# Summing the four channel tiles of the convolution on GpSimd, ahead of one product with ones, in stage 3 of a hybrid layer

## The chip, the cores and the metric

The kernel runs on one core of a Trainium2 chip. The metric is the device time of one execution in microseconds (us), lower is better; three runs of the kernel before gave a median of 2404.4 us (2403.93 to 2405.28).

## The reference

The program is one layer of a hybrid backbone for 256 context tokens and 2048 latent tokens of 1024 channels: a gated linear attention in parallel with a Conformer convolution, one output projection, and a mixture of 16 experts. What the change touches is the LayerNorm of the convolution over its 512 channels, which is taken before the output projection:

```
def _layernorm(x, g, b):
    xc = xf - jnp.mean(xf, axis=-1, keepdims=True)
    y = xc * lax.rsqrt(jnp.mean(xc * xc, axis=-1, keepdims=True) + EPS)
    return y * g + b
u = jax.nn.silu(_layernorm(u, conv_ln_g, conv_ln_b))
out = jnp.einsum('btc,cd->btd', jnp.concatenate([o, u], axis=-1), w_out)
```

Channels lie on the 128 partitions, so that the mean over 512 channels is a sum over four tiles of 128 partitions each. The attention output o of the same stage is the part within a chunk, computed earlier, plus the product of the decayed queries with the state that enters each chunk.

## The kernel before, in words

The kernel is written by hand: each engine has its own program, in order, and engines meet at counting semaphores. Nothing reorders the work at run time. Five stages follow one another. Stage 2 computes projections, convolution and attention per block and parks its results in DRAM. Stage 3 reads them back. Stages 4 and 5 route the tokens and run the experts.

Stage 3 goes over five blocks: block 0 with 256 context tokens (2 tiles of 128) and blocks 1 to 4 with 512 latent tokens (4 tiles each). While TensorE multiplies block m by the output projection (`out_half`, three products per 128 channels, 24 products to a half), it prepares block m+1, which the code calls `prep`. Where it matters here, each engine's order in `stage3(m)` is:

- TensorE (lines 2015 to 2065): the first tile of block m; `row_T(g0 - 1)` (line 1970: eight transposes of the row tile finished last, into banks 4 and 5); `conv_mean(prep)` (line 1914: ones times each of the four convolution tiles, into bank 6); `router(g0 - 1)` (line 1979), which needs ScalarE's eviction of those transposes (line 1139); `inter(prep, (0,))` (line 1904: head 0 times the states, into bank 7); half of an `out_half`; `inter(prep, (1,))`, into bank 6, after `centre` has read the means from it; then the rest.
- `inter` waits for `r_bs`: all eight columns of the backward state of block `prep`, a recurrence that VectorE runs in `back_states` (line 2609: four small instructions per column, 32 per block, each with two inputs in SBUF).
- VectorE, in order: `back_states(prep, ...)`, the copy of the carry (line 2619), `centre(prep)` (line 2625: four instructions that subtract the mean, after `r_me`), `logit_rows(g0 - 1)`, `add_inter`, the residual of the next tile.
- ScalarE: the eviction (line 1139), then `conv_squares(prep)` (line 1073, after `centre`), then the statistics of the next tile.
- GpSimd (lines 1507 to 1517): per block the low halves of the concatenated input (`cat_lo`, line 1454, an elementwise subtraction of 128x512 values), and behind those of block 1 the `routing_constants` of stage 4 (lines 1482 to 1505), a chain of 45 small instructions, each waiting for the one before.
- SyncE: `load_c(m)` (line 662) loads the four convolution tiles of block m once `cat_lo` of block m-1 is done; it counts up `r_c`.

The buffer `sq` holds four tiles of squares per block; `conv_squares` writes it, `sums` (line 1922) reads it and counts up `r_st`. The stage is followed by a serial routing phase and then by the experts, on which TensorE is busy nearly throughout.

Of the kernel before, what the change touches and what calls it, by code (L numbers as in the profile page):

```python
# [47 lines left out]
T3 = [TP] + [BT] * NBLK  # L48
# [50 lines left out]
def hybrid_layer(nc, x_prompt, x_sample, state_gla_fwd, state_gla_bwd, c, c_ctx, norm_mix_g, norm_ffn_g,  # L99
# [5 lines left out]
    ALU = mybir.AluOpType  # L105
# [3 lines left out]
    with ctx:  # L109
        def sb(name, shape, dt=f32):  # L110
            return ctx.enter_context(nc.sbuf_tensor(name, shape, dt))

        def sem(name):
            return ctx.enter_context(nc.semaphore(name))

        def sig(name, p, l=None, late=0):
            return Sig(sem(name), p, l, 0, late)
# [19 lines left out]
        ones = sb("ones", [128, 128])  # L137
# [45 lines left out]
        psum = [ctx.enter_context(nc.psum_tensor(f"bank{i}", [128, 512], f32)) for i in range(8)]  # L183
# [42 lines left out]
        def part(name, m, h):  # L226

            return W3[name][:, h * BT:h * BT + T3[m]]

        def cat_f(m):  # L230
            return W3["cat"].rearrange("p (k t) -> p k t", k=KC)[:, :, 0:T3[m]]
# [78 lines left out]
        def row_tile(t):  # L310
# [54 lines left out]
        s_pf, s_pb, s_pp = sig("s_pf", 2, 4), sig("s_pb", 2, 4), sig("s_pp", 4, 8)  # L365
# [8 lines left out]
        r_qS, r_o, r_r, r_c = sem("r_qS"), sem("r_o"), sem("r_r"), sem("r_c")  # L374
# [4 lines left out]
        r_in, r_o1, r_sq, r_me, r_xc, r_csq = (sem("r_in"), sem("r_o1"), sem("r_sq"), sem("r_me"), sem("r_xc"),  # L379
                                               sem("r_csq"))  # L380
        r_st, r_sr, r_rc, r_bc = sem("r_st"), sem("r_sr"), sem("r_rc"), sem("r_bc")
        r_or, r_on, r_cn, r_si = sem("r_or"), sem("r_on"), sem("r_cn"), sem("r_si")
        r_y, r_x2, r_ev, r_ro, r_lg = sem("r_y"), sem("r_x2"), sem("r_ev"), sem("r_ro"), sem("r_lg")
        r_T, r_hi, r_lo = s_uh.again(0), s_hhi.again(0), s_hlo.again(0)
        r_sh, r_sl = s_zt.again(0), s_z.again(0)
        r_lt, r_co = s_pf.again(0), s_pb.again(0)
        r_wo = [Sig(s_m1[i], 0, 0, 16) for i in range(3)]
        r_x = [s_xin[0].again(16, 32), s_xin[1].again(16, 32)]
        r_s2, r_r2, r_i2, r_xn, r_xT = (s_sq.again(2, 4), s_rt.again(2, 4), s_rstd.again(2, 4), s_xn.again(2, 4),
# [5 lines left out]
        def upto(eng, sig_, n):  # L395

            eng.wait_ge(sig_.sem, sig_.base + n)

        def piece(m, t, half):

            i = 2 * half + t if NT3[m] == 2 else (3 * half + t if t < 3 else 6 + half)
            return 2 * G3[m] + i + 1
# [115 lines left out]
        def wait_pos(eng, s, v):  # L518
            if isinstance(v, int) and v <= 0:
                return  # L520
            eng.wait_ge(s, v)
# [853 lines left out]
        def _(pool):  # L1375
# [76 lines left out]
            def cat_lo(m, t, half):  # L1452
                upto(pool, r_hi, piece(m, t, half))
                pool.tensor_tensor(cat_hl[:, 1, 4 * half:4 * half + 4, 128 * t:128 * t + 128],  # L1454
                                   cat_f(m)[:, 4 * half:4 * half + 4, 128 * t:128 * t + 128],
                                   cat_hl[:, 0, 4 * half:4 * half + 4, 128 * t:128 * t + 128].bitcast(f32),
                                   ALU.subtract).then_inc(r_lo.sem, 1)
# [16 lines left out]
            def routing_constants():  # L1474

                def chain(ins):
                    n_c[0] += 1
                    ins.then_inc(k_c, 1)
                    pool.wait_ge(k_c, n_c[0])
# [22 lines left out]
                for out, pattern, cm in ((iota_a[:, :], [[16, 16]], 0), (iota_b[:, :], [[1, 16]], 0),  # L1502
                                         (iota_p[:, :], [[1, CAPP]], 0), (lat_id[:, :], [[128, NL]], 1),
                                         (pr_id[:, :, :], [[128, 2], [0, 2]], 1)):
                    chain(pool.iota(out, pattern, base=0, channel_multiplier=cm, allow_small_or_imprecise_dtypes=True))

            for m in range(NBLK + 1):
                for half in range(2):
                    if m == 0:
                        final.wait(pool, s_conv if half == 0 else s_cstr, TAPS if half == 0 else s_cstr.l)  # L1510
                    for t in range(min(NT3[m], 3)):
                        cat_lo(m, t, half)
                if NT3[m] == 4:
                    cat_lo(m, 3, 0)
                    cat_lo(m, 3, 1)
                if m == 1:
                    routing_constants()
# [120 lines left out]
        def _(pe):  # L1638
# [252 lines left out]
            def inter(m, heads=range(H)):  # L1891
                T = T3[m]
                pe.wait_ge(r_qS, 48 * (m + 1))
                pe.wait_ge(r_bs, 2 * G3[m] + NC3[m])
                for h in heads:
                    if h == 0:
                        wait_pos(pe, r_on, 4 * m)
                    elif h == 1:
                        pe.wait_ge(r_xc, 4 * m + 4)
                    else:  # L1900
                        pe.wait_ge(r_o1, 4 * m + h - 1)
                    for cc in range(NC3[m]):
                        for v in (0, 64):
                            ins = pe.matmul(psum[7 - h % 2][v:v + 64, 64 * cc:64 * cc + 64],  # L1904
                                            S3[:, cc + 1, 128 * h + v:128 * h + v + 64],
                                            part("q", m, h)[:, 64 * cc:64 * cc + 64], start=True, stop=True)
                            if cc == NC3[m] - 1:
                                ins.then_inc(r_in, 1)

            def conv_mean(m):  # L1910
                pe.wait_ge(r_c, 16 * (m + 1))
                wait_pos(pe, r_cn, 4 * m)
                for ct in range(4):
                    last = pe.matmul(psum[6][:, 0:T3[m]], ones[:, :], cat_f(m)[:, 4 + ct, :], start=(ct == 0),  # L1914
                                     stop=(ct == 3))
                last.then_inc(r_me, 1)
# [27 lines left out]
            def out_half(g, q, k0=0, k1=KC):  # L1944
                m = M_OF[g]
                t = g - G3[m]
                if g >= 2 and k0 == 0:
                    pe.wait_ge(r_y, 2 * (g - 2) + q + 1)
                elif q == 0 and k0 == 0:
                    pe.wait_ge(r_gr, 4)  # L1950
                for k in range(k0, k1):
                    if g == 0 and q == 0:
                        pe.wait_ge(r_wl, k + 1)
                    if q == 0 and k % 4 == 0:
                        upto(pe, r_lo, piece(m, t, k // 4))
                    a = cat_hl[:, :, k, 128 * t:128 * t + 128]
                    last = three(psum[2 * (g % 2) + q][:, :], a[:, 0], a[:, 1], wo_hl[:, 0, k, 512 * q:512 * q + 512],
                                 wo_hl[:, 1, k, 512 * q:512 * q + 512], k == 0, k == KC - 1)
                if k1 == KC:
                    last.then_inc(r_T.sem, 1)  # L1960
# [55 lines left out]
            def stage3(m):  # L2016
                g0, prep = G3[m], m + 1 if m < NBLK else None
                out_half(g0, 0)
                if m > 1:
                    router(g0 - 2)  # L2020
                    out_half(g0, 1, 0, 4)
                    router_sum(g0 - 2)
                    out_half(g0, 1, 4, KC)
                else:
                    out_half(g0, 1)
                if m > 0:
                    row_T(g0 - 1)
                if prep is None:
                    last_tiles(g0)
                    return  # L2030
                conv_mean(prep)
                if m > 0:
                    router(g0 - 1)
                inter(prep, (0,))
                out_half(g0 + 1, 0, 0, 4)
                inter(prep, (1,))
                if m > 0:
                    router_sum(g0 - 1)
                out_half(g0 + 1, 0, 4, KC)
                inter(prep, (2, 3))  # L2040
                row_T(g0)
                if NT3[m] == 2:
                    out_half(g0 + 1, 1, 0, 4)
                    sums(prep)
                    out_half(g0 + 1, 1, 4, KC)
                    router(g0)
                    router_sum(g0)
                    spread(prep)
                    return
                out_half(g0 + 1, 1)  # L2050
                if m == 3:
                    prompt_turn(prep)
                router(g0)
                sums(prep)
                router_sum(g0)
                out_half(g0 + 2, 0)
                row_T(g0 + 1)
                if m == 3:
                    upto(pe, p_v, P_COPY)
                spread(prep, g0 + 2)  # L2060
                router(g0 + 1)
                out_half(g0 + 3, 0, 0, 4)
                router_sum(g0 + 1)
                out_half(g0 + 3, 0, 4, KC)
                out_half(g0 + 3, 1)
                row_T(g0 + 2)
# [49 lines left out]
            for m in range(NBLK + 1):  # L2116
                stage3(m)
# [1149 lines left out]
```

## Time and profile before

| | |
|---|---|
| median of three runs | 2404.4 us |
| span of the profiled execution | 2406.7 us |
| TensorE matmul busy | 2242.9 us (93%) |
| VectorE busy | 1667.3 us (69%) |
| ScalarE busy | 1194.0 us (50%) |
| GpSimd busy | 712.7 us (30%) |

The page gives busy times per engine over the whole span. Stage 3 lies between about 725 and 1070 us of it. All durations below are of the one profiled execution, whose span is 2.3 us above the median of the timed runs; the page shows no time of that execution outside its span. In the views a time is in us from the span's start, a bracket names the idle time of the engine ahead of an instruction and what ended it, and xN is a count of like instructions merged into one row.

### The profile page before, as it was taken

The numbers are of one execution on the slowest core, as the hardware profiler recorded it, in microseconds if no ns is written. First come the engines' busy times: TensorE is split into PE (matmuls) and PEld (weight loads), VectorE is DVE, ScalarE is ACT, GpSimd is POOL, SyncE is SP. The second block draws the span as 40 slices with busy tenths as digits, with TensorE's granted clock in tenths as the row PEclk, the third lists the DMA queues.
The fourth block names the chain that finished last, engine by engine and source line by source line (L and its number), as shares of the span: only waits on it lengthen the run. The fifth ranks groups of instructions, "written<-read, shape, count | busy, mean of one in ns | idle before, by whom it ended". The sixth has DMA issues, their size and how long they took to land.

```text
span 2406.7 us, 43831 instructions
## 1 busy us (share of the span) xinstructions
PE 2242.9 (93%) x16687; PEld 2055.1 (85%) x16687; DVE 1667.3 (69%) x2936; ACT 1194.0 (50%) x1935; POOL 712.7 (30%) x654
## 2 busy tenths in 40 slices
PE   3889999999996899975999999999999999999995
PEld 3877878788785677763999999999999999999995
DVE  1879979799788766667666655665566656666585
ACT  3766364553524454431545554555445554555574
POOL 1000000000001311101354455544554455534541
PEclk8989999999998999987999999999999999999998
DMA  6987576757747566355476677666775677666986
GB/s 225 370 319 220 200 251 229 263 193 250 236 145 264 158 210 193 106 176 139 149 206 185 193 198 213 188 185 197 197 211 180 179 212 198 199 192 179 299 250 245
DMA packets 291030, 505.80 MB, mean 210 GB/s; under 512 B 27713, under 2 KB 234302, under 8 KB 275296
## 3 DMA queue, kind: packets, MB, share of 16 engines
q1 hardware_dynamic: 251792, 377.81, 48.1%
q0 software_dynamic: 39120, 126.38, 19.4%
q8 instruction: 78, 1.28, 0.2%
q14 instruction: 40, 0.33, 0.0%
HBM read 405.61 MB, written 98.53 MB: 209 GB/s over the span
## 4 chain that ended last, share of the span: by engine, by line
PE 60%; DVE 5%; DMA 2%; issue 1%; ACT 1%; POOL 0%; SPq 0%; DVEq 0%; POOLq 0%; ACTq 0%
PE bank L1650 19%; PE bank L1652 19%; PE bank L1651 19%; DMA out_dram<-work_exp 1%; PE bank L1904 1%; DVE work_exp L2918 1%; DVE work_proj L2558 1%; PE bank L1970 1%; PE bank L1914 1%; PE bank L1922 1%; DVE work_exp L3181 1%; PE bank L1979 0%; POOL cat_hl L1454 0%; DMA work_exp<-x_rows 0%; DVE hl_exp L3097 0%
## 5 line engine op out<-in xcount | busy, mean ns | idle before, releaser
L1650 PE MATMUL bank<-act_hl_exp,hl_exp 128*128 128x288 f32 x3072 | 909.8, 296 | 11.5 <-DVE hl_exp L3097 7.5
L1651 PE MATMUL bank<-act_hl_exp,hl_exp 128*128 128x288 f32 x3072 | 907.5, 295 | 1.0 <-issue 0.8
L1652 PE MATMUL bank<-act_hl_exp,hl_exp 128*128 128x288 f32 x3072 | 905.7, 295 | 0.0
L1650 PEld LDWEIGHTS bank<-act_hl_exp,hl_exp 128*128 128x128 f32 x3072 | 577.2, 188 | 12.5 <-DVE hl_exp L3097 9.0
L1651 PEld LDWEIGHTS bank<-act_hl_exp,hl_exp 128*128 128x128 f32 x3072 | 578.1, 188 | 2.5 <-issue 2.5
L1652 PEld LDWEIGHTS bank<-act_hl_exp,hl_exp 128*128 128x128 f32 x3072 | 579.2, 189 | 0.2 <-issue 0.2
L3097 DVE TENSOR_TENSOR hl_exp<-work_exp,hl_exp 128x1024 fp32r<-128x1024 f32 x192 | 231.3, 1226 | 205.8 <-ACT hl_exp L1238 195.4
L3097 DVE TENSOR_TENSOR hl_exp<-raw_exp,hl_exp 128x1024 fp32r<-128x1024 f32 x192 | 231.4, 1221 | 196.5 <-ACT hl_exp L1238 176.7
L2558 DVE SCALAR_TENSOR_TENSOR work_proj<-work_proj,wcv 128x392 f32<-128x392 f32 (+12 forms) x600 | 338.8, 635 | 1.2
L1238 ACT ACTIVATE hl_exp<-work_exp 128x1024 fp32r<-128x1024 f32 x192 | 199.2, 1054 | 201.3 <-PE bank L1652 199.6
L1238 ACT ACTIVATE hl_exp<-raw_exp 128x1024 fp32r<-128x1024 f32 x192 | 198.6, 1053 | 163.8 <-PE bank L1652 135.4
L1588 POOL DMA_INDIRECT x_rows<-work_exp x135 | 247.5, 1833 | 60.3 <-issue 44.8
L1565 POOL TENSOR_TENSOR act_hl_exp<-work_exp,act_hl_exp 128x288 fp32r<-128x288 f32 x128 | 155.3, 1232 | 364.8 <-ACT act_hl_exp L1264 364.8
L1650 PE MATMUL bank<-act_hl_proj,hl_proj 128*128 128x512 f32 (+1 forms) x640 | 238.8, 373 | 6.4 <-DVE hl_proj L2385 6.4
L1652 PE MATMUL bank<-act_hl_proj,hl_proj 128*128 128x512 f32 (+1 forms) x640 | 234.4, 366 | 0.0
L1651 PE MATMUL bank<-act_hl_proj,hl_proj 128*128 128x512 f32 (+1 forms) x640 | 234.4, 366 | 0.0
L1427 POOL DMA_DIRECT2D hl_proj<-park_w x80 | 43.3, 542 | 601.0 <-PE bank L1652 507.6
L1553 POOL DMA_INDIRECT work_exp<-h_rows,work_exp x135 | 153.5, 1137 | 50.1 <-issue 38.3
L1249 ACT ACTIVATE work_exp<-work_exp 128x256 f32<-128x256 f32 x240 | 102.2, 496 | 90.3 <-DVE work_exp L3108 57.8
L1650 PEld LDWEIGHTS bank<-act_hl_proj,hl_proj 128*128 128x128 f32 x640 | 123.0, 192 | 27.3 <-issue 8.9
L1652 PEld LDWEIGHTS bank<-act_hl_proj,hl_proj 128*128 128x128 f32 x640 | 122.7, 192 | 19.3
L1651 PEld LDWEIGHTS bank<-act_hl_proj,hl_proj 128*128 128x128 f32 x640 | 123.0, 192 | 17.8
(408 smaller groups left out, 3314.3 us busy)
## 6 DMA issues: line engine op xcount, KB each, us to landing
hl_proj<-park_w POOLq DMA_DIRECT2D x80, 1024.0 KB, 6.1
raw_exp<-in_w_e_gate_dram SPq DMA_DIRECT2D x32, 1024.0 KB
raw_exp<-in_w_e_up_dram SPq DMA_DIRECT2D x32, 1024.0 KB
work_exp<-in_w_e_gate_dram SPq DMA_DIRECT2D x32, 1024.0 KB
work_exp<-in_w_e_up_dram SPq DMA_DIRECT2D x32, 1024.0 KB
raw_exp<-in_w_e_down_dram SPq DMA_DIRECT2D x32, 1024.0 KB
work_exp<-in_w_e_down_dram SPq DMA_DIRECT2D x32, 1024.0 KB
park_w<-hl_proj SPq DMA_DIRECT2D x8, 2048.0 KB, 12.2
```

The source lines that it names most:

```text
L1238: act.activation(half_out(j, q, 0, is_last(e)), half_in(src, j, q, is_last(e)), ACT.Copy).then_inc(s_hi, 1)
L1249: last = act.activation(h32e[:, k % 2, a:z], xT[:, k % 2, a:z], ACT.Identity, scale=A2q[:, cnd, k:k + 1], bias=sh2q[:, cnd, k:k + 1])
L1427: pool.dma_start(hl[:, j % 2, q], park_w[j, :, q]).then_inc(s_w[j % 2][q].sem, 16)
L1553: pool.indirect_dma_start(xg[:, b, :], None, h2_rows[:, :], bass.IndirectOffsetOnAxis(ap=ids_g[:, b:b + 1], axis=0)).then_inc(e_gat, 16)
L1565: pool.tensor_tensor(xe_hl[:, 1, k, :], h32e[:, k % 2, :], xe_hl[:, 0, k, :].bitcast(f32), ALU.subtract)\
L1588: pool.indirect_dma_start(x2_quarters[:, :], bass.IndirectOffsetOnAxis(ap=ids_s[:, b:b + 1], axis=0), y_t[:, b, :], None, compute_op=ALU.a ...
L1650: pe.matmul(out, lh, rh, start=first, stop=False)
L1651: pe.matmul(out, lh, rl, start=False, stop=False)
L1652: return pe.matmul(out, ll, rh, start=False, stop=last_)
L1904: ins = pe.matmul(psum[7 - h % 2][v:v + 64, 64 * cc:64 * cc + 64], S3[:, cc + 1, 128 * h + v:128 * h + v + 64], part("q", m, h)[:, 64 * cc ...
L2558: dve.scalar_tensor_tensor(out=ac[:, :, a0:a1], in0=uu[:, :, a0 + off:a1 + off], scalar=wcv[:, ct, w:w + 1], in1=ac[:, :, a0:a1], op0=ALU. ...
L3097: dve.tensor_tensor(half_out(j, q, 1, is_last(e)), half_in(src, j, q, is_last(e)), half_out(j, q, 0, is_last(e)).bitcast(f32), ALU.subtrac ...
```

## The change

For blocks 1 to 4, GpSimd adds the four convolution tiles: two additions of pairs into two tiles of `sq`, and, behind a wait for both, the addition of the two. TensorE then makes one product with ones in place of four, after a wait for that sum, and the step stands behind `router(g0 - 1)` and `inter(prep, (0,))` instead of ahead of them. GpSimd does its additions ahead of the `cat_lo` of the same block, so behind everything that it issued for the block before. Block 0 keeps its four products. The new semaphore count `r_ps` goes on from one of stage 2.

```diff
+        r_ps = s_pp.again(0)
...
+            def conv_total(m):
+                pool.wait_ge(r_c, 16 * (m + 1))
+                pool.wait_ge(r_st, 2 * m)
+                for i in range(2):
+                    pool.tensor_tensor(part("sq", m, i), cat_f(m)[:, 4 + 2 * i, :], cat_f(m)[:, 5 + 2 * i, :], ALU.add)\
+                        .then_inc(r_ps.sem, 1)
+                upto(pool, r_ps, 3 * m - 1)
+                pool.tensor_tensor(part("sq", m, 0), part("sq", m, 0), part("sq", m, 1), ALU.add).then_inc(r_ps.sem, 1)
+
             for m in range(NBLK + 1):
+                if m > 0:
+                    conv_total(m)
                 for half in range(2):
...
             def conv_mean(m):
+                wait_pos(pe, r_cn, 4 * m)
+                if m > 0:
+                    upto(pe, r_ps, 3 * m)
+                    pe.matmul(psum[6][:, 0:T3[m]], ones[:, :], part("sq", m, 0), start=True, stop=True).then_inc(r_me, 1)
+                    return
                 pe.wait_ge(r_c, 16 * (m + 1))
-                wait_pos(pe, r_cn, 4 * m)
...
-                conv_mean(prep)
                 if m > 0:
                     router(g0 - 1)
                 inter(prep, (0,))
+                conv_mean(prep)
                 out_half(g0 + 1, 0, 0, 4)
                 inter(prep, (1,))
```

## Rows read from the trace of the kernel before

**Rows 1.** The chain that ended last, by engine, and TensorE in stage 3.
```profile
PE 60%; DVE 5%; DMA 2%; issue 1%; ACT 1%; POOL 0%; SPq 0%; DVEq 0%; POOLq 0%; ACTq 0%
...
815.00:1064.00 249.00, 247.23 (x1636) 187.02 (x1634) 167.74 (x421) 113.03 (x180) 48.87 (x75) 0.99 0.51 163
```

**Rows 2.** Timeline of TensorE around the preparation of block 3 (start, duration).
```profile
893.53 1.03 PE L1970 MATMUL bank<-ident,work_out 128*128 128x128 f32 x8
894.40 3.60 PE L1914 MATMUL bank<-work_out,ones 128*128 128x512 f32 x8
897.93 0.65 PE L1979 MATMUL bank<-work_out 128*32 128x128 f32 x16
898.50 1.15 PE L1904 MATMUL bank<-work_out 128*64 128x64 f32 x32
902.57 1.15 PE L1904 MATMUL bank<-work_out 128*64 128x64 f32 x32
```

**Rows 3.** The same timeline, block 2.
```profile
827.64 1.04 PE L1970 MATMUL bank<-ident,work_out 128*128 128x128 f32 x8
829.10 3.70 PE L1914 MATMUL bank<-work_out,ones 128*128 128x512 f32 x8 [0.42 <-DMA work_out<-park_c]
...
833.30 1.15 PE L1904 MATMUL bank<-work_out 128*64 128x64 f32 x32
```

**Rows 4.** The same timeline, block 1.
```profile
780.15 3.59 PE L1914 MATMUL bank<-work_out,ones 128*128 128x512 f32 x8
783.68 1.15 PE L1904 MATMUL bank<-work_out 128*64 128x64 f32 x32
```

**Rows 5.** Timeline of GpSimd: low halves of block 1, then the routing constants, first and last.
```profile
817.66 6.63 POOL L1454 TENSOR_TENSOR cat_hl<-work_out,cat_hl 128x512 fp32r<-128x512 f32 x5 [2.19 <-ACT cat_hl L1106]
824.23 0.20 POOL L1482 MEMSET work_exp<- 128x128 bf16 x1
...
839.70 1.02 POOL L1505 IOTA work_exp<- 128x16 f16 x5
```

**Rows 6.** GpSimd's line 1454: durations in ns, min/median/max.
```profile
L1454 POOL TENSOR_TENSOR cat_hl<-work_out,cat_hl x36: 1260/1294/1472, 765.4 to 1015.1; 128x512 fp32r<-128x512 f32 x36
```

**Rows 7.** Loads of the convolution tiles: SyncE's issue for block 1 and its landing, then for block 3.
```profile
L662 SPq DMA_DIRECT2D work_out<-park_c x1: 326/326/326, 772.7 to 772.7; - x1
...
DMA to landing us min/median/max: 5.8/5.8/5.8
...
887.45 0.32 SPq L662 DMA_DIRECT2D work_out<-park_c x1
...
DMA to landing us min/median/max: 4.8/4.8/4.8
```

**Rows 8.** Timeline of VectorE: recurrence of the states in blocks 1, 2 (twice) and 3; centre.
```profile
771.53 10.43 DVE L2609 SCALAR_TENSOR_TENSOR work_out<-work_out,dec 64x128 f32<-64x128 f32 x32
...
817.05 8.63 DVE L2609 SCALAR_TENSOR_TENSOR work_out<-work_out,dec 64x128 f32<-64x128 f32 x12
...
825.90 6.26 DVE L2609 SCALAR_TENSOR_TENSOR work_out<-work_out,dec 64x128 f32<-64x128 f32 x20
...
891.84 3.55 DVE L2609 SCALAR_TENSOR_TENSOR work_out<-work_out,dec 64x128 f32<-64x128 f32 x12
...
898.03 2.48 DVE L2625 SCALAR_TENSOR_TENSOR work_out<-bank,work_out 128x512 f32<-128x512 f32 x4 [2.18 <-PE bank L1914]
```

**Rows 9.** VectorE's line 2609 between 820 and 821 us: durations in ns, min/median/max.
```profile
L2609 DVE SCALAR_TENSOR_TENSOR work_out<-work_out,dec x2: 1379/1380/1380, 820.4 to 821.8; 64x128 f32<-64x128 f32 x2
```

**Rows 10.** Timeline of ScalarE: eviction of the transposed rows, block 3.
```profile
894.60 1.08 ACT L1139 ACTIVATE work_out<-bank 128x512 f32<-128x512 f32 x2 [6.70 <-PE bank L1970]
```

**Rows 11.** Windows of 1 us: TensorE busy (instructions), granted clock, DMA share, GB/s.
```profile
729.00:730.00 1.00, 0.00 (x0) 1.00 0.81 231
...
731.00:732.00 1.00, 1.00 (x4) 0.50 1.30 524
...
733.00:734.00 1.00, 1.00 (x3) 0.57 0.99 410
...
766.00:767.00 1.00, 0.23 (x1) 0.50 1.06 213
...
771.00:772.00 1.00, 1.00 (x5) 0.80 0.93 381
```

## The prediction

> **What bounds the kernel now.** I read the chain of work that ended last first, then the windows of stage 3: TensorE carries the chain, and from 815 to 1064 us it is busy for 247.23 of 249 us [rows 1]. So in this stretch TensorE's own time is the time of the stage, and any idle time put into its queue adds to the total. Then I read TensorE's timeline where the step stands. In block 3 the transposes end at 894.56, the four products with ones take 3.60 us, and router and head 0's state product follow without a gap [rows 2]. Block 2 is alike but for 0.42 us of waiting for the load of the convolution tiles [rows 3]; block 4 repeats block 3 some 65 us later. Last I read the other engines around those moments, since the change hands TensorE's step to GpSimd: what GpSimd has queued [rows 5], when the tiles land [rows 7], and what VectorE does meanwhile [rows 8].
>
> **What is removed.** Four products with ones are eight records in 3.60 us [rows 2], 0.90 us for one. One instead of four takes 2.7 us off TensorE in each of blocks 1 to 4: 10.8 us, were nothing to wait for.
>
> **What the move uncovers.** The router stood behind the products, and these hid ScalarE's eviction of the transposes, 894.60 to 895.68 [rows 10]. Now it comes straight behind the transposes and waits for the eviction, about 1.1 us. On the other side the half `out_half` behind the step must now alone hide the four centring instructions on VectorE before bank 6 is written again: that half runs from 899.65 to 902.57 [rows 2], 2.9 us, and centring takes 2.48 us [rows 8]. It just fits; without the cover it would cost up to 2.5 us a block. So with a sum that is ready in time a block wins at most 2.7 - 1.1 = 1.6 us.
>
> **When GpSimd's sum is ready.** An addition of 128x512 values is not in the trace, but a subtraction of the same shape on the same engine is: 1.26 us at least, 1.47 at most [rows 6], 1.33 beside VectorE's recurrence (6.63 us for five) [rows 5]. Three of them and a wait of some 0.1 us between make 3.9 us alone, 4.1 beside VectorE; with 1.47, 4.5. They start when the tiles land and GpSimd has come to them.
>
> *Block 2* decides. GpSimd's order puts its sum behind `routing_constants`, which run from 824.23 to 839.70 + 1.02 = 840.72 [rows 5]. None of that is needed before stage 4, yet the queue is in order. The tiles themselves land at about 829.1 [rows 3]. So the sum is ready at 840.72 + 3.95 = 844.7. TensorE has its transposes done at 828.7, eviction and router at 830.4; VectorE's recurrence ends at 825.90 + 6.26 = 832.2 [rows 8], so head 0's product runs to 833.3, and then TensorE stands idle for 11.4 us. One product: 845.6. In the kernel before the same place (the end of head 0's product, 833.30 + 1.15 less the overlap of its last record) is at 834.4 [rows 3]. Loss: **11.2 us**; with additions of 1.47 us, 11.8. What is queued behind the wait on TensorE is the rest of the block, every product of it; on VectorE centring waits, and behind it logits and the residual; ScalarE waits for centring. Nothing of these runs ahead, so it moves as a whole.
>
> *Blocks 1, 3 and 4: VectorE and GpSimd hinder each other.* Between 817.05 and 825.68 twelve of VectorE's recurrence instructions took 8.63 us, beside five GpSimd subtractions from 817.66 to 824.29; the twelve from 891.84 took 3.55 us with GpSimd idle, 0.296 each [rows 5, 8]. Beside GpSimd one lasts 1.38 us [rows 9]: one per GpSimd instruction. So three additions in 4.1 us let VectorE through three times where it would have done 13.9: the recurrence ends 3.2 us later. In the kernel before, the four products hid that recurrence's end; now head 0's product needs it first.
>
> Block 3: tiles land at 887.45 + 4.8 = 892.25 [rows 7]. By then 1.4 of the twelve are done; three go beside the additions (to 896.35), and 7.6 x 0.296 = 2.25 follow: 898.6 instead of 895.4. Head 0 to 899.7, one product to 900.6, against 899.6 before: loss **1.0 us** (1.4 with slow additions). The router's 1.1 us lie inside that wait. Block 4, the same: 1.0.
>
> Block 1: tiles land at 772.7 + 5.8 = 778.5 [rows 7]. VectorE's 32 instructions go to 781.96, 0.326 each [rows 8]; 10.6 are left, three go beside the additions (to 782.6), 7.6 x 0.326 = 2.5: 785.1. TensorE is through with its tile at 780.2 [rows 4] and idles for 4.9 us. Head 0 to 786.2, product to 787.1, against 783.68 + 1.08 = 784.8: loss **2.3 us**.
>
> **The granted clock.** The trace shows what idle time does to the product that follows. After idle time to 730.4 the clock fell from 1.00 to 0.50 (1.2 for 2.4 GHz) and came back within 733 to 734, about 3 us; after a longer, mostly idle stretch TensorE restarted at 766.8 and the clock rose within 771 to 772, 4.4 us [rows 11]. At half clock half the time is lost. Block 2, idle for 11.4 us: 1.5 to 2.2, I take 2.0. Block 1, idle for 4.9: between nothing and 2.2; the row nearest to it is the first one, so 1.4. Blocks 3 and 4, idle for 1.1 and 2.3 us with the router between: nothing to 1.5 each; no row is like it, I take the middle, 0.7.
>
> **The sum.** Block 1: 2.3 + 1.4 = 3.7. Block 2: 11.2 + 2.0 = 13.2. Blocks 3 and 4: 1.7 each. Together 20.3 us. Behind stage 3 nothing takes it back: the routing is serial, and the experts keep TensorE busy. On the profiled execution that is 2406.7 + 20.3 = 2427.0; its span is 2.3 us over the median of the timed runs, and I add the sum to the median: 2424.7 us. SyncE gets no new wait; its loads shift with the block. Ahead of `cat_lo` the additions cost nothing, since those wait for ScalarE some 20 us longer. With all lows, 2.3 + 11.2 + 1.5 + 1.0 + 1.0 = 17.0: 2421; with all highs, 4.9 + 14.0 + 2.9 + 2.9 = 24.7: 2429.
>
> **Rivals.** (a) *GpSimd gives way, not VectorE*, in blocks 1, 3 and 4: the additions come through only as the recurrence ends. Block 3: 895.4 + 3.9 = 899.3, product to 900.2, +0.6; block 1: 781.96 + 3.9 = 785.9, product to 786.8, +2.0. With block 2's 13.2 and 1.4 of clock: 17.8, or 2422. Against it: the subtractions lengthened by 0.07 us only, the recurrence instructions by a second [rows 6, 9]. The Trainium skill's page "SBUF — State Buffer", section "Who interferes with whom", states that a VectorE instruction with two SBUF inputs contends with a GpSimd instruction that reads SBUF, and that whichever issues first holds the pair while the other blocks. By that rule, since VectorE's string is already running when the additions come, (a) would be the case if the string never let go; the rows of 817 to 826 show it let go after each instruction.
> (b) *They don't hinder each other there*: block 1 waits for 781.96 only, product to 784.0, -0.8; blocks 3 and 4 -1.3 each; with 13.2 in block 2, +9.8: 2414. Against it: rows 9.
> (c) *Not slower*: the sum of block 2 doesn't wait for the routing constants. This decides as soon as these end before 832.2 - 3 = 829; then block 2 gives -0.2, and with (b)'s others the sum is -3.6: 2400.8, no change by measurement. The full 1.6 us in all four blocks would be needed for 2398. Against it: the order of the code, and a chain of 16.5 us that starts at 824.23 [rows 5].
> (d) *More is lost*: centring isn't hidden behind half an `out_half` because additions and clock shift it, 2.5 us more a block: 2434.
>
> **How the numbers follow.** Forecast 0.75, (a) 0.07, (b) 0.08, (c) 0.05, (d) 0.05. A measurement of this kernel tells about 0.2% (4.8 us) from no change. Faster by more: 0.02, within: 0.04, slower: 0.94. The forecast's own range is 2421 to 2429; taking in (a) and (b), 2414 to 2430.
>
> **What would show it.** In the profile after: line 1914's idle time in block 2 near 11 us, ended by GpSimd; no such wait in block 3, where head 0's product waits for VectorE's line 2609 instead; recurrence instructions of 1.3 us or more beside the additions; a granted clock of 0.5 behind block 2's wait. I am wrong if GpSimd's additions of block 2 start before 835 us, or if the distance from block 2's transposes to its half `out_half` grows by much less than 11 us.

## The result and the profile after

The changed kernel takes 2430.3 us against 2404.8 us; the ratio is 1.0096, 95% interval 1.0081 to 1.0110, or 23 us (19 to 26) more. The ratio compares the means of the four runs on each side; the medians lie 25.5 us apart. A repetition gave 1.0090 (1.0076 to 1.0104).

The page of the changed kernel has its span, and the chain that ended last by engine, to be read beside [rows 1]:

```profile
span 2420.6 us, 43798 instructions
...
PE 61%; DVE 5%; issue 1%; ACT 1%; POOL 1%; DMA 1%; POOLq 0%; SPq 0%; DVEq 0%; ACTq 0%
```

The span alone tells too little: it is 13.9 us longer than before, because this execution was some 4 us quicker ahead of the blocks that the change touches and some 4 us quicker behind them. The kernel before spreads as well (2401 to 2412 us). So I compare within stage 3, from the transposes (line 1986 now) to head 1's product (the second row of line 1916), which is the first place behind the moved step that before and after have in common. The timeline of TensorE, blocks 1 to 4, start, duration, and in brackets the idle time ahead and what ended it; it answers to [rows 2 to 4]:

```profile
781.66 1.97 PE L1916 MATMUL bank<-work_out 128*64 128x64 f32 x32 [5.00 <-issue]
...
788.07 1.15 PE L1916 MATMUL bank<-work_out 128*64 128x64 f32 x32
...
827.83 1.03 PE L1986 MATMUL bank<-ident,work_out 128*128 128x128 f32 x8
830.04 0.64 PE L1995 MATMUL bank<-work_out 128*32 128x128 f32 x16 [1.17 <-ACT work_out L1140]
833.38 1.97 PE L1916 MATMUL bank<-work_out 128*64 128x64 f32 x32 [2.69 <-issue]
845.02 2.04 PE L1926 MATMUL bank<-work_out,ones 128*128 128x512 f32 x2 [9.67 <-POOL work_out L1515]
...
851.09 1.15 PE L1916 MATMUL bank<-work_out 128*64 128x64 f32 x32
...
907.23 1.03 PE L1986 MATMUL bank<-ident,work_out 128*128 128x128 f32 x8
909.44 0.64 PE L1995 MATMUL bank<-work_out 128*32 128x128 f32 x16 [1.17 <-ACT work_out L1140]
912.19 1.97 PE L1916 MATMUL bank<-work_out 128*64 128x64 f32 x32 [2.11 <-issue]
914.09 2.08 PE L1926 MATMUL bank<-work_out,ones 128*128 128x512 f32 x2
...
919.83 1.15 PE L1916 MATMUL bank<-work_out 128*64 128x64 f32 x32
...
976.45 1.06 PE L1986 MATMUL bank<-ident,work_out 128*128 128x128 f32 x8 [0.35 <-DVE logits L2709]
978.69 0.64 PE L1995 MATMUL bank<-work_out 128*32 128x128 f32 x16 [1.18 <-ACT work_out L1140]
980.67 1.15 PE L1916 MATMUL bank<-work_out 128*64 128x64 f32 x32 [1.34 <-issue]
...
985.60 1.15 PE L1916 MATMUL bank<-work_out 128*64 128x64 f32 x32
```

Line 1926 is the one product: two records instead of eight. In block 2 TensorE waits 9.67 us for GpSimd's last addition (line 1515). In blocks 2 to 4 the router waits for the eviction (block 1 has no router there). In all four blocks head 0's product waits under the name "issue", that is, for nothing that the view can name. What it waits for is read from the other engines: GpSimd's additions (lines 1512 and 1515) and VectorE's recurrence (line 2625, blocks 1 and 3), to be read beside [rows 5, 8]:

```profile
839.95 1.02 POOL L1506 IOTA work_exp<- 128x16 f16 x5
841.05 2.48 POOL L1512 TENSOR_TENSOR work_out<-work_out 128x512 f32<-128x512 f32 x2
843.61 1.26 POOL L1515 TENSOR_TENSOR work_out<-work_out 128x512 f32<-128x512 f32 x1
...
906.00 2.58 POOL L1512 TENSOR_TENSOR work_out<-work_out 128x512 f32<-128x512 f32 x2 [4.88 <-DMA work_out<-park_c]
908.66 1.27 POOL L1515 TENSOR_TENSOR work_out<-work_out 128x512 f32<-128x512 f32 x1
```

```profile
769.05 12.51 DVE L2625 SCALAR_TENSOR_TENSOR work_out<-work_out,dec 64x128 f32<-64x128 f32 x32
...
905.53 6.55 DVE L2625 SCALAR_TENSOR_TENSOR work_out<-work_out,dec 64x128 f32<-64x128 f32 x12
```

The additions of block 2 start right behind the last routing constant, 12 us after the tiles had landed. The twelve recurrence instructions of block 3 take 6.55 us beside the additions, where they took 3.55 [rows 8]; they end at 912.08, and head 0's product starts at 912.19. That is the wait called "issue".

Windows of 1 us of TensorE in the changed kernel (busy, granted clock, DMA share, GB/s), as in [rows 11]:

```profile
832.00:833.00 1.00, 0.00 (x0) 0.87 0.99 401
833.00:834.00 1.00, 0.62 (x12) 0.50 0.99 350
...
849.00:850.00 1.00, 1.00 (x4) 0.59 0.00 0
...
911.00:912.00 1.00, 0.00 (x0) 0.63 0.36 121
...
917.00:918.00 1.00, 1.00 (x4) 0.50 0.00 0
918.00:919.00 1.00, 1.00 (x5) 0.96 0.00 0
...
980.00:981.00 1.00, 0.33 (x11) 1.00 0.10 33
```

The mean over the windows at the edges gives the moments: the clock is at its lower level (0.50, 1.2 GHz) from 832.7 to 849.8 in block 2 and from 911.3 to 918.1 in block 3; in block 4 it doesn't fall.

Block by block, transposes to head 1's product in us (block 1, which has no transposes there: from the end of its tile's products), and for block 4 with the 0.35 us ahead of the transposes:

| block | before | after | more | forecast |
|---|---|---|---|---|
| 1 | 7.59 | 11.58 | 4.0 | 3.7 |
| 2 | 9.74 | 23.26 | 13.5 | 13.2 |
| 3 | 9.04 | 12.60 | 3.6 | 1.7 |
| 4 | 9.04 | 9.50 | 0.5 | 1.7 |
| sum | | | 21.6 | 20.3 |

### The profile page after: what moved, and what is told of

It reads as the page before. It is cut to its first block, busy times and chain, and to the rows that moved or that the text cites. A ratio compares the mean times of both kernels' runs of the same rounds, so it can differ in the third digit from the quotient of the medians.

```text
span 2420.6 us, 43798 instructions
## 1 busy us (share of the span) xinstructions
PE 2237.0 (92%) x16663; PEld 2053.7 (85%) x16663; DVE 1675.6 (69%) x2936; ACT 1193.6 (49%) x1935; POOL 729.5 (30%) x666
## 3 DMA queue, kind: packets, MB, share of 16 engines
q8 instruction: 77, 1.26, 0.2%
## 4 chain that ended last, share of the span: by engine, by line
PE 61%; DVE 5%; issue 1%; ACT 1%; POOL 1%; DMA 1%; POOLq 0%; SPq 0%; DVEq 0%; ACTq 0%
PE bank L1662 19%; PE bank L1664 19%; PE bank L1663 19%; PE bank L1916 1%; DVE work_proj L2574 1%; PE bank L1986 1%; DVE work_out L2625 1%; PE bank L1938 1%; DMA work_exp<-x_rows 1%; DVE work_exp L2934 1%; DMA h_rows<-work_out 0%; PE bank L2155 0%; POOL cat_hl L1455 0%; DVE wo_hl L2724 0%; PE bank L1926 0%
## 5 line engine op out<-in xcount | busy, mean ns | idle before, releaser
L1600 POOL DMA_INDIRECT x_rows<-work_exp x135 | 241.6, 1790 | 60.3 <-issue 36.0
L1565 POOL DMA_INDIRECT work_exp<-h_rows,work_exp x135 | 161.3, 1195 | 50.1 <-issue 38.3
```

Source lines behind the costliest of these rows:

```text
L1565: pool.indirect_dma_start(xg[:, b, :], None, h2_rows[:, :], bass.IndirectOffsetOnAxis(ap=ids_g[:, b:b + 1], axis=0)).then_inc(e_gat, 16)
L1600: pool.indirect_dma_start(x2_quarters[:, :], bass.IndirectOffsetOnAxis(ap=ids_s[:, b:b + 1], axis=0), y_t[:, b, :], None, compute_op=ALU.a ...
```

## The experiments

Theory: the queue order on GpSimd costs most (block 2); the shared access of GpSimd and VectorE to SBUF, the on-chip memory that both read, and the half clock cost the rest. Rivals: the move with its uncovered waits costs most; or something else than GpSimd's reading makes the recurrence slow. Below, "more" is by the timed runs against the kernel before beside them, and by block from the traces as in the table.

**The changed kernel again.**

> The changed kernel unaltered, once more, for the spread of its times (2422 to 2435 us so far) and a second profile. If the loss is GpSimd's queue order, every execution shows TensorE waiting about 10 us for GpSimd's third addition in block 2, and what differs between executions lies elsewhere (the granted clock). If that wait were an accident of one execution, it is missing or of another size here.

Measured: 1.0090, 22 us more. Block by block +4.1, +13.4, +3.5, +0.6. TensorE's timeline:

```profile
851.44 2.05 PE L1926 MATMUL bank<-work_out,ones 128*128 128x512 f32 x2 [10.53 <-POOL work_out L1515]
```

The wait in block 2 is no accident, and the blocks repeat to 0.2 us.

**Routing constants behind the sum of block 2.**

```diff
                 if m > 0:
                     conv_total(m)
+                if m == 2:
+                    routing_constants()
...
-                if m == 1:
-                    routing_constants()
```

> The changed kernel with one line moved: the routing constants stand behind the sum of block 2 on GpSimd instead of ahead of it. Theory (the queue order costs 13 us in block 2, the shared access of GpSimd and VectorE the rest): block 2 then only waits for VectorE's recurrence, 3 us longer; its loss falls from 13.5 to 3 to 4.5 us and the time by 9 to 10.5 us, to some 10 to 14 us above the kernel before. Rival (the loss is the uncovered router and the granted clock in all blocks): the time falls by less than 3 us.

Measured: 1.0046 (1.0033 to 1.0058), 11 us more; blocks +4.1, +4.5, +2.5, +0.5. One line of order on GpSimd takes back about half of the loss, 9 us of block 2's 13.5. GpSimd, VectorE and TensorE in block 2:

```profile
835.89 2.71 POOL L1512 TENSOR_TENSOR work_out<-work_out 128x512 f32<-128x512 f32 x2 [4.82 <-DMA work_out<-park_c]
```

```profile
835.03 6.60 DVE L2625 SCALAR_TENSOR_TENSOR work_out<-work_out,dec 64x128 f32<-64x128 f32 x12
```

```profile
841.74 1.98 PE L1916 MATMUL bank<-work_out 128*64 128x64 f32 x32 [4.51 <-issue]
843.65 2.08 PE L1926 MATMUL bank<-work_out,ones 128*128 128x512 f32 x2
```

Now the additions start as the tiles land, and block 2 becomes like block 3: the recurrence is lengthened, head 0 waits for it, and the clock falls. That the uncovered waits were the main cause is refuted.

**The move alone.** Four products, behind head 0's state product; nothing on GpSimd.

```diff
-                conv_mean(prep)
                 if m > 0:
                     router(g0 - 1)
                 inter(prep, (0,))
+                conv_mean(prep)
```

> The kernel before with the move alone: four products with ones behind head 0's state product, nothing on GpSimd. By the working of the prediction: block 1 +1.9 us (head 0's product waits for the recurrence till 782.0), block 2 +2.5, blocks 3 and 4 +1.5 each (router behind the eviction, 896.4 for head 0, products to 901.1 against 899.6): +7.4 us, and up to 3 us more of clock. Rival (the move is free, all loss is GpSimd's): no change.

Measured: 1.0030 (1.0020 to 1.0039), 7 us more; blocks +1.3, +3.9, +1.3, +1.2, together 7.7. Block 3 on TensorE:

```profile
903.23 0.65 PE L1979 MATMUL bank<-work_out 128*32 128x128 f32 x16 [1.18 <-ACT work_out L1139]
903.81 1.15 PE L1904 MATMUL bank<-work_out 128*64 128x64 f32 x32
904.89 3.70 PE L1914 MATMUL bank<-work_out,ones 128*128 128x512 f32 x8
...
911.31 1.15 PE L1904 MATMUL bank<-work_out 128*64 128x64 f32 x32
```

The eviction, hidden before, costs its 1.2 us where nothing else is waited for. In blocks 1 and 2 the products had also hidden the end of the recurrence. Block 2's 3.9 us are the 2.5 expected of the waits and some 1.3 us of clock, which fell behind idle times of 1.17 and 1.81 us.

**The sum, with the step in its old place.**

```diff
+                conv_mean(prep)
                 if m > 0:
                     router(g0 - 1)
                 inter(prep, (0,))
-                conv_mean(prep)
```

> The changed kernel with the move undone: GpSimd's sum and the one product stay, the step stands ahead of the router again. By the same working: block 2 still waits for the sum at 844.7, router and head 0 follow, +12.9 us and about 2 us of clock; block 1 waits for the sum till 782.6 and for the recurrence till 785.1, +1.4 and 1.4 of clock; blocks 3 and 4 wait 1.8 us for the sum and then for the recurrence, +0.1 each and up to 1.5 of clock: 18 to 21 us above the kernel before, within 4 us of the changed kernel. Rival (the place of the step is what costs): back to the time of the kernel before, give or take 5 us.

Measured: 1.0075 (1.0061 to 1.0088), 18 us more; blocks +3.0, +15.6, 0.0, -0.4. TensorE in blocks 2 and 3:

```profile
846.70 2.04 PE L1926 MATMUL bank<-work_out,ones 128*128 128x512 f32 x2 [16.14 <-POOL work_out L1515]
...
913.81 1.10 PE L1926 MATMUL bank<-work_out,ones 128*128 128x512 f32 x2 [1.84 <-POOL work_out L1515]
...
915.91 1.15 PE L1916 MATMUL bank<-work_out 128*64 128x64 f32 x32 [0.43 <-issue]
```

Some 4 us better than the changed kernel (18 us more against 22 to 23; the intervals overlap, the block sums are 18.2 and 21.6), and most of what remains is block 2. In blocks 3 and 4 one product in the old place comes out about even: of the 2.7 us saved, block 3 loses 1.84 waiting for the sum and 0.43 for the recurrence; block 4 doesn't wait for the sum, but 0.38 us ahead of the transposes, 0.21 for the eviction and 1.35 for the recurrence. So the place matters less than the order on GpSimd.

**No additions.**

```diff
                 if m > 0:
-                    conv_total(m)
...
-                    upto(pe, r_ps, 3 * m)
-                    pe.matmul(..., part("sq", m, 0), start=True, stop=True)
+                    pe.wait_ge(r_c, 16 * (m + 1))
+                    pe.matmul(..., cat_f(m)[:, 4, :], start=True, stop=True)
```

> The changed kernel without GpSimd's additions: TensorE's one product takes the first convolution tile alone, so three quarters of the mean are left out. By the working: block 1 -0.8 us, block 2 -0.2, blocks 3 and 4 -1.3 each, together -3.6 us against the kernel before: what the one product wins when nothing is waited for, less the uncovered eviction. Rival (TensorE's 2.7 us per block come through in full): -10 us.

Measured: 0.9988 (0.9978 to 0.9998), 3 us less; blocks -1.4, +2.7, -1.3, -1.3. TensorE in block 2 and the end of block 3:

```profile
832.13 1.98 PE L1914 MATMUL bank<-work_out 128*64 128x64 f32 x32 [1.81 <-issue]
...
903.75 1.15 PE L1914 MATMUL bank<-work_out 128*64 128x64 f32 x32
```

Blocks 3 and 4 win the 1.3 us forecast, no more: 2.7 from the product, 1.2 given back at the router, some 0.2 elsewhere. Block 2 missed (-0.2 expected). Head 0's product waits 1.8 us for the recurrence, which the -0.2 contained; but behind the two waits the clock falls, its product takes 1.98 us instead of 1.15, and up to head 1's product the fall costs 2.8 us, the whole miss. Even a free sum would have been worth only 0.1% in this order.

**Additions behind the recurrence.** The routing constants are moved as above, and GpSimd waits for the recurrence's end.

```diff
                 pool.wait_ge(r_st, 2 * m)
+                pool.wait_ge(r_bs, 2 * G3[m] + NC3[m])
```

> As the run with the routing constants moved, and GpSimd's additions wait for the end of VectorE's recurrence, so that they never run beside it. If the shared access makes VectorE slow, its recurrence instructions beside which additions ran (1.3 us) are back at 0.3 us and the recurrence ends 3 us earlier; but the sum is then ready 4 us behind its end: block 1 +2.1, block 2 +2.6, blocks 3 and 4 +0.65 each, and 3 to 7 us of clock: 9 to 13 us above the kernel before, no clear change against the run with the constants moved. If something else makes the recurrence slow, it stays as long as it is and the time rises by another 3 us per block.

Measured: 1.0054 (1.0041 to 1.0067), 13 us more, no clear change against 1.0046; blocks +5.0, +5.0, +2.5, +1.0. VectorE and TensorE, block 3 and, in the last two rows, block 4:

```profile
899.68 3.56 DVE L2626 SCALAR_TENSOR_TENSOR work_out<-work_out,dec 64x128 f32<-64x128 f32 x12
```

```profile
907.54 1.10 PE L1927 MATMUL bank<-work_out,ones 128*128 128x512 f32 x2 [2.24 <-POOL work_out L1516]
912.92 1.15 PE L1917 MATMUL bank<-work_out 128*64 128x64 f32 x32
...
975.25 1.10 PE L1927 MATMUL bank<-work_out,ones 128*128 128x512 f32 x2 [2.25 <-POOL work_out L1516]
979.06 1.15 PE L1917 MATMUL bank<-work_out 128*64 128x64 f32 x32
```

The recurrence is back at 3.56 us for twelve, so it was the additions beside it that stretched it. But TensorE now waits for the sum instead: recurrence and additions each take time between the landing of the tiles and the product, and beside one another or in turn they end alike. Blocks 3 and 4 differ by the clock alone: with equal waits, from the one product to head 1's it takes 5.4 us in block 3, where the clock fell, and 3.8 in block 4, where it didn't.

**Memsets for the additions.** The routing constants are moved as above.

```diff
-                    pool.tensor_tensor(part("sq", m, i), cat_f(m)[:, 4 + 2 * i, :], cat_f(m)[:, 5 + 2 * i, :], ALU.add)\
-                        .then_inc(r_ps.sem, 1)
+                    pool.memset(part("sq", m, i), 0.0).then_inc(r_ps.sem, 1)
...
-                pool.tensor_tensor(part("sq", m, 0), part("sq", m, 0), part("sq", m, 1), ALU.add).then_inc(r_ps.sem, 1)
+                pool.memset(part("sq", m, 0), 0.0).then_inc(r_ps.sem, 1)
```

> As the run with the routing constants moved, but GpSimd's three additions are three memsets of the same tiles, which read nothing; the mean is left out (the product with ones runs over zeros). If it is GpSimd's reading of SBUF that holds VectorE's two-input recurrence up, the recurrence instructions stay near 0.3 us beside the memsets and the time is that of the run without additions, 2 to 4 us under the kernel before. If any GpSimd instruction does it, those beside the memsets last as long as a memset, and the time lies between.

Measured: 0.9983 (0.9973 to 0.9994), 4 us less, as without additions; blocks -0.1, +1.1, -1.3, -1.3. GpSimd and VectorE in block 3:

```profile
893.12 0.99 POOL L1512 MEMSET work_out<- 128x512 f32 x2 [4.94 <-DMA work_out<-park_c]
```

```profile
892.59 3.55 DVE L2624 SCALAR_TENSOR_TENSOR work_out<-work_out,dec 64x128 f32<-64x128 f32 x12
```

Three GpSimd instructions that only write lie within the twelve recurrence instructions, and these take 3.55 us as with GpSimd idle. So it is not GpSimd's activity as such. The Trainium skill's page "SBUF — State Buffer", section "Who interferes with whom", states that a VectorE instruction with two SBUF inputs contends with a GpSimd instruction that reads SBUF, not with one that only writes it; these two rows agree. The memsets are also shorter (0.5 us for 1.3), so a hold-up of half a microsecond each would have been seen, but not one of a few tens of nanoseconds. That a GpSimd instruction reads SBUF doesn't by itself cost VectorE that instruction's length, though: in the kernel before, twenty recurrence instructions of block 2 run beside the routing constants' selections, which read a small tile, and last 0.45 us at most:

```profile
L1485 POOL TENSOR_SCALAR_AFFINE_SELECT work_exp<-work_exp x8: 338/432/512, 824.8 to 828.8; 128x128 bf16<-128x128 bf16 x8
L2609 DVE SCALAR_TENSOR_TENSOR work_out<-work_out,dec x20: 346/352/446, 825.9 to 831.8; 64x128 f32<-64x128 f32 x20
```

So the runs show the hold-up for additions and subtractions of 128x512 values; what part of it is due to their size, their number of inputs or their type is not shown.

**A version from the findings.** The sum for blocks 3 and 4 alone; more of the next tile's products around the step. Blocks 1 and 2 as in the kernel before.

```diff
...
+                if prep > 2:
+                    out_half(g0 + 1, 0, 0, 4)
+                    router(g0 - 1)
+                    inter(prep, (0,))
+                    conv_mean(prep)
+                    out_half(g0 + 1, 0, 4, KC)
+                    inter(prep, (1,))
+                    router_sum(g0 - 1)
+                    inter(prep, (2, 3))
+                    out_half(g0 + 1, 1, 0, 4)
+                    row_T(g0)
+                    out_half(g0 + 1, 1, 4, KC)
...
```

> A version built from the findings: the sum on GpSimd for blocks 3 and 4 alone (where nothing long is queued ahead of it), half of the next tile's products moved ahead of the router, which covers the eviction and the longer recurrence, and a half behind the step to cover the centring; blocks 1 and 2 as in the kernel before. Head 0's product then starts at 898.7 instead of waiting idle, the one product ends at 900.6, and heads 2 and 3 end 1.9 us earlier than before: 2 us per block, 4 us under the kernel before (0.17%). Rival (another wait takes the place, above all the row tile's transposes behind VectorE's residual, which shifts with head 1): no change or up to 2 us slower.

Measured: 0.9986 (0.9976 to 0.9996), 3.4 us less (1 to 6): faster than both kernels, by little. From block 3's transposes to the last ones of the stage it takes 169.6 us, 3.0 less than before. It was to be 4 us. TensorE's timeline shows where the rest went:

```profile
902.78 1.15 PE L1916 MATMUL bank<-work_out 128*64 128x64 f32 x32 [0.63 <-issue]
...
918.21 0.64 PE L1995 MATMUL bank<-work_out 128*32 128x128 f32 x16 [0.38 <-ACT work_out L1140]
...
962.08 1.06 PE L1986 MATMUL bank<-ident,work_out 128*128 128x128 f32 x8 [0.32 <-DVE logits L2723]
```

Small rests of the same waits: the recurrence, the eviction, and VectorE's logits, which stand within the lengthened recurrence.

## Why the forecast came out right, and where it missed

The forecast of 2424.7 us was 20.3 us above the kernel before; 22 and 23 were measured by the ratios, so sign and size hold. The median of the four runs, 2430.3 us, lies 5.6 us over the forecast, above its own range (2421 to 2429) and at the very end of the wide one (2414 to 2430). Part of that may be the spread of one kernel's times: the median of the kernel before itself came out between 2404.4 and 2406.9 us. Point by point:

- *What bounds the kernel*: held. The waiting that the blocks gained came out in the time: the block sums and the timed runs agree in all runs to 2.5 us (21.6 and 23; 11.6 and 11; 7.7 and 7; 18.2 and 18), while the intervals of the timed runs are some 3 us to either side.
- *Block 2, 11.2 us and 2.0 of clock*: held. From the transposes to the one product it took 17.2 us, 17.1 were forecast; the clock behind it cost 2.2. Together 13.5 us were lost for 13.2. (That the forecast 844.7 us and the measured 845.02 fall together as times is chance: this execution came 3.7 us earlier to block 1 and lost 4.0 there.) Moving the constants gave 9 us back, which shows the cause.
- *Block 1, 3.7*: held, 4.0; the idle time was 5.00 us for 4.9.
- *Uncovered eviction, 1.1*: held, 1.17, and shown alone by the move without the sum. *Centring just covered*: held, no block shows a wait for it. Rival (d), which had it uncovered, did not come about.
- *The recurrence slowed to one instruction per addition*: held in size (6.55 us for twelve; the working gives 1.4 x 0.296 + 4.1 + 7.6 x 0.296 = 6.8). The time alone could not have told this from rival (a), whose 2422 us lie within the forecast's range; the rows did. The run with additions behind the recurrence is (a) built on purpose, and it costs about as much as the run that differs from it by that wait alone. The runs without additions and with memsets are (b) and (c) together: 3 to 4 us less where -3.6 was worked out, but that is in part luck, as their blocks give only -1.3 and -1.6; block 2 came out 2.9 and 1.3 us worse than the -0.2 worked out, because the working had no clock there.
- *Blocks 3 and 4, 1.7 each*: **this term missed, in both directions**, 3.6 and 0.5; that 4.1 for 3.4 looks near is luck. In block 3 the geometry held (head 0 began 4.96 us behind the start of the transposes; forecast 5.1), but the clock cost 2.7 us and not 0.7: at the lower level from 911.3 to 918.1, where my high end of 1.5 us came from a spell of 3 us. In block 4 the clock never fell. The middle between two ends described neither block. And the recurrence of block 4 cost less behind the transposes, since the additions ran earlier there, 973.25 against the transposes' 976.45, where in block 3 it was 906.00 against 907.23; I had carried block 3's sum over to block 4 although the landings differ. In the repetition the additions of block 4 came later, 2.3 us ahead of the transposes, and the recurrence was held up behind these (head 0 began after 4.7 us); as the clock stayed up there too, the block again lost only 0.6.
- *Not foreseen*: the transposes of block 4 waited 0.35 us for VectorE's logits, which stand in the middle of the recurrence and are held up with it. In the repetition they didn't wait.

That block 4's landing differs stood in the trace of the kernel before. Its tiles landed 4.7 us behind this issue on SyncE, at 955.9, and its transposes began at 958.68, 2.8 us later; in block 3 it was 1.3 us [rows 2, 7].

```profile
951.15 0.32 SPq L662 DMA_DIRECT2D work_out<-park_c  x1
```

Open is why the times of one kernel spread by 4 to 12 us between executions; the blocks compared here repeat to 0.2 us in the two profiles of the changed kernel, and 6.2 of the 7.5 us between these two lie ahead of block 1.

## What to carry to other kernels

Work handed to an idle engine is late by what stands in that engine's queue, not by its load: read the queue at the moment when the input lands. Before a step is moved, list what it hid on either side; here four products of 3.6 us hid an eviction and the end of a recurrence, and taking 2.7 us off them was worth 1.3 us a block at best in the changed order. A wait that is put down to "issue" is named by looking for the instruction on another engine that ends just then.

## What the runs showed of the hardware

When GpSimd adds or subtracts tiles of 128x512 values beside VectorE's recurrence, the two take turns instruction by instruction: a VectorE instruction of 0.35 us then lasts as long as GpSimd's, 1.3 to 1.4 us, while GpSimd's grow from 1.26 to 1.5 us at most; with memsets, nothing, and beside the selections, 0.1 us at most. The Trainium skill's page "SBUF — State Buffer", section "Who interferes with whom", calls the shared ports an exclusive lock and lets the order of issue decide which engine blocks. The rows agree for VectorE's single instructions beside an addition; they show in addition that a string of them doesn't keep the other engine out, and that GpSimd's part of the waiting is small.

The granted clock fell after idle times of 1.17 and 2.11 us with 0.64 us of work between (block 3), and also after 1.17 and 1.81 us (block 2 without additions); it didn't after 0.35, 1.18 and 1.34 us (block 4), nor after 1.18 us alone (block 3 of the move alone). But the lengths of the waits don't decide it alone: it stayed up after 1.18 and 1.86 us in block 4 of the repetition, and with the additions behind the recurrence it fell behind waits of 1.17 and 2.24 us in block 3, while behind 1.17 and 2.25 us, with the same work between, it didn't in block 4. What else decides is open. A wait that TensorE suffers near such sizes can cost its own length or nearly twice that (3.3 us of idle time and 2.7 of clock in block 3).
